# Moving half of the expert hand-over ahead of the last weight unit, and rotating VectorE's expert loop, in a two-layer hybrid decoder step

## The chip, the cores and the metric

The kernel runs on one core of a Trainium2 chip. The metric is device time in microseconds (us). TensorE is the matrix engine, ACT is ScalarE, DVE is VectorE, POOL is GpSimd, SP is the engine that issues the loads of weights.

## What is computed

One inference step of a 2-layer decoder over 256 prompt tokens and 8 sample tokens (264 in all, width 1024), in float32. Layer 0 has a mixer and a dense SwiGLU, layer 1 a mixer and a mixture of experts. The change touches the experts alone:

```python
logits = (t @ router_w).astype(f32)
top_v, top_i = lax.top_k(logits, TOP_K)          # 2 of 8 experts a token
probs = jax.nn.softmax(top_v, axis=-1)
for e in range(N_EXPERTS):
    y = (silu(t @ w1[e]) * (t @ w3[e])) @ w2[e]  # 1024 -> 3584 -> 1024
    out = out + gates[:, e:e + 1] * y
```

## The kernel before

Each engine runs its own instruction stream in the order in which it is written; semaphores tie the streams together. A wait in a stream holds everything written behind it.

**Numbers.** float32 products are made of three matmuls on values split in a high and a low part (`mm3`, L1370 to L1372). The high part is a copy to fp32r by ACT (`hi`, L507), the low part is a subtraction by DVE (`lo`, L795).

**Weights.** Every weight matrix comes in units of 128 x 2048 elements (1 MB). SP loads a unit to one of 6 slots of `raw` as soon as `lo` has read that slot's last unit (semaphore `split`). ACT writes `w_hi`, DVE writes `w_lo`, each with 3 slots; `hi` waits until TensorE has used the unit three places before (`used`), `lo` waits for `hi` (`hi_made`), TensorE waits for `lo` (`split`). A unit is 12 matmuls of 128 x 512.

**Experts.** The tokens of an expert are gathered into a block of 128 slots; one block holds every expert's tokens here. An expert has `EX_STEPS` = 7 steps of 512 hidden columns, and there are 8 experts, so 56 steps of 6 units. Step i takes six units, `EX_BASE + 4` to `EX_BASE + 9`: two halves of w1 and two halves of w3 for step i + 1, then two halves of w2 for step i. TensorE's order in `step` (L1705) is `up_half` with units 4 and 5, `turn(i)` (transposes of the gated values of step i), `up_half` with units 6 and 7, then in step 5 of an expert `turn_slots` (eight transposes of the next expert's tokens, L1656), and `down_half` with units 8 and 9. After step 5 it waits for all of `xg_hi` and `xg_lo`, since step 6 already multiplies the next expert's first w1 units with the new `xg`.

**Hand-over.** `xg` holds the split tokens of an expert, in two halves of four chunks. After `turn_slots` ACT copies them from two PSUM banks (`gather_high(it, half)`, L709), and DVE subtracts (`gather_low(it, half)`, L1258), each half after its high part. In step 5 (`turns` given) both are written behind unit 9. This happens for each of the 8 experts, the last time for a block that may follow.

**Gate.** In each step DVE multiplies `silu` of the w1 product with the w3 product (`gate`, L1274), between `lo` of unit 4 and `lo` of unit 5. It waits for a count of `used`, given as `w3_used`. `used` counts every half that TensorE has finished, 6 a step. For step i the w3 product is done at i x 6 + `FF_USED` + 2; at i = 0 of a block, whose first four units come without a w2 unit, at `FF_USED` + 4.

**The loops.** ACT and TensorE loop over experts 0 to 6 with the body "expert, then step 6" and then do the last expert. DVE does expert 0, and loops over experts 1 to 7 with the body "step 6 of the one before, then expert". In `expert`, DVE has steps 0 to 2 written out, a loop over steps 3 and 4, and step 5.

Of the kernel before, what the change touches and what calls it, by code (L numbers as in the profile page):

```python
# [34 lines left out]
D_FF, D_FFE, EXPERTS = 2816, 3584, 8  # L35
# [14 lines left out]
RAW, SPLIT = 6, 3  # L50
# [7 lines left out]
EX_STEPS = D_FFE // 512  # L58
# [6 lines left out]
FF_USED = 2 * FF_STEPS  # L65
# [14 lines left out]
def trunk(nc, x_prompt, x_sample, state_hgrn, state_lru, state_conv, norm1_g, w_in, lower_bounds,  # L80
# [5 lines left out]
    with ctx:  # L86
# [172 lines left out]
        def unit_of(base, i=0):  # L259

            return base % RAW, base % SPLIT, 16 * (base // RAW + 1) + 16 * i, base + RAW * i
# [225 lines left out]
        def _(act):  # L487
# [11 lines left out]
            def hi(base, i=0, done=None):  # L499

                r, s, lands, u = unit_of(base, i)
                act.wait_ge(landed[r], lands)
                if done is not None:
                    act.wait_ge(*done)
                elif u >= SPLIT:
                    act.wait_ge(*freed(u - SPLIT))
                act.activation(w_hi[:, s, :], raw[:, r, :], ACT.Copy).then_inc(hi_made, 1)  # L507
# [165 lines left out]
            with act.Fori(0, (FF_STEPS - 1) // 2) as i:  # L673
                for k in range(2):
                    s = i * 2 + (k + 1)
                    b = FF_BASE + 2 + 3 * k
# [29 lines left out]
            def gather_high(it, half):  # L706

                act.wait_ge(xg_turned, START + it + 1)
                act.activation(xg[:, 0, 4 * half:4 * half + 4, :],  # L709
                               ps[:, 5 + half, :].rearrange("p (c n) -> p c n", c=4),  # L710
                               ACT.Copy).then_inc(xg_hi, 1)

            def unit(j, i):
                hi(EX_BASE + j, i, (used, i * RAW + (FF_USED + j - SPLIT + 1)))

            def silu(s, w1_used):
                act.wait_ge(used, w1_used)
                act.wait_ge(g_done, START + s)
                act.activation(ex_silu[:, :], ps[:, 0, :], ACT.Silu).then_inc(silu_done, 1)

            def turned_high(s):
                act.wait_ge(g_turned, START + s + 1)
                act.activation(gT[:, 0, :, :].rearrange("p j n -> p (j n)"), ps[:, 2, :],  # L723
                               ACT.Copy).then_inc(gT_hi, 1)

            def step(i, turns=None):


                for j in range(4):
                    unit(4 + j, i)  # L730
                turned_high(i)
                silu(i + 1, i * RAW + (FF_USED + 6))
                unit(8, i)
                unit(9, i)
                if turns is not None:
                    gather_high(turns, 0)
                    gather_high(turns, 1)

            def expert(b, e):
                i = b * BLOCK_STEPS + e * EX_STEPS  # L740
                with act.Fori(1, EX_STEPS - 1) as s:
                    step(i + (s - 1))
                step(i + (EX_STEPS - 2), b * EXPERTS + e + 1)

            def expert_block(b):
                i = b * BLOCK_STEPS
                if isinstance(b, int):
                    gather_high(0, 0)
                    gather_high(0, 1)
                for j in range(3 if isinstance(b, int) else 0, 4):  # L750
                    unit(j, i)
                silu(i, i * RAW + (FF_USED + 2))
                with act.Fori(0, EXPERTS - 1) as e:
                    expert(b, e)
                    step(i + e * EX_STEPS + (EX_STEPS - 1))
                expert(b, EXPERTS - 1)
                unit(4, i + (BLOCK_STEPS - 1))
                unit(5, i + (BLOCK_STEPS - 1))
                turned_high(i + (BLOCK_STEPS - 1))
# [23 lines left out]
        def _(dve):  # L783
# [7 lines left out]
            def lo(base, i=0):  # L791

                r, s, _, u = unit_of(base, i)
                dve.wait_ge(hi_made, u + 1)
                dve.tensor_tensor(w_lo[:, s, :], raw[:, r, :], w_hi[:, s, :].bitcast(F32),  # L795
                                  ALU.subtract).then_inc(split, 1)
# [402 lines left out]
            def make_pick(it, column):  # L1199

                dve.wait_ge(slots_done, START + it)
                for t in range(3):
                    dve.tensor_scalar(pick[:, t, :], iota[:, :],
                                      place[:, t, bass.ds(column, 1)], None, ALU.is_equal
                                      ).then_inc(pick_ready, 1)
# [49 lines left out]
            def gather_low(it, half):  # L1255

                dve.wait_ge(xg_hi, it * 2 + (half + 1))
                dve.tensor_tensor(xg[:, 1, 4 * half:4 * half + 4, :],  # L1258
                                  ps[:, 5 + half, :].rearrange("p (c n) -> p c n", c=4),
                                  xg[:, 0, 4 * half:4 * half + 4, :].bitcast(F32), ALU.subtract  # L1260
                                  ).then_inc(xg_lo, 1)

            def y_out(it, i, half, ahead=4):

                dve.wait_ge(used, i * RAW + (FF_USED + ahead))
                dve.wait_ge(y_free, START + it)
                dve.tensor_copy(y_f[:, 512 * half:512 * half + 512], ps[:, 3 + half, :]
                                ).then_inc(y_ready, 1)

            def gate(s, w3_used):  # L1270
                dve.wait_ge(used, w3_used)
                dve.wait_ge(silu_done, s + 1)
                dve.wait_ge(g_turned, START + s)
                dve.tensor_tensor(ex_g[:, :], ex_silu[:, :], ps[:, 1, :], ALU.mult  # L1274
                                  ).then_inc(g_done, 1)

            def turned_low(s):
                dve.wait_ge(gT_hi, s + 1)
                dve.tensor_tensor(gT[:, 1, :, :].rearrange("p j n -> p (j n)"), ps[:, 2, :],  # L1279
                                  gT[:, 0, :, :].rearrange("p j n -> p (j n)").bitcast(F32),  # L1280
                                  ALU.subtract).then_inc(gT_split, 1)

            def step(i, w3_used, it=None, e=None, turns=None):

                lo(EX_BASE + 4, i)
                gate(i, w3_used)
                lo(EX_BASE + 5, i)
                if it is not None:
                    y_out(it, i, 0)
                lo(EX_BASE + 6, i)  # L1290
                if it is not None:
                    y_out(it, i, 1)
                lo(EX_BASE + 7, i)
                turned_low(i)
                lo(EX_BASE + 8, i)
                if it is not None:
                    make_pick(it + 1, e + 1)
                lo(EX_BASE + 9, i)
                if turns is not None:
                    gather_low(turns, 0)  # L1300
                    gather_low(turns, 1)

            def expert(b, e, w3_used):
                it, i = b * EXPERTS + e, b * BLOCK_STEPS + e * EX_STEPS
                step(i, w3_used, it, e)
                for s in range(1, 3):
                    step(i + s, (i + s) * RAW + (FF_USED + 2))
                slot_tokens(it + 1)
                with dve.Fori(4, EX_STEPS - 1) as s:
                    step(i + (s - 1), (i + (s - 1)) * RAW + (FF_USED + 2))  # L1310
                n = i + (EX_STEPS - 2)
                step(n, n * RAW + (FF_USED + 2), turns=it + 1)

            def expert_block(b):
                i = b * BLOCK_STEPS
                if isinstance(b, int):
                    gather_low(0, 0)
                    gather_low(0, 1)
                for j in range(3 if isinstance(b, int) else 0, 4):
                    lo(EX_BASE + j, i)  # L1320
                expert(b, 0, i * RAW + (FF_USED + 4))
                with dve.Fori(1, EXPERTS) as e:
                    n = i + (e * EX_STEPS - 1)
                    step(n, n * RAW + (FF_USED + 2))
                    expert(b, e, (n + 1) * RAW + (FF_USED + 2))
                n = i + (BLOCK_STEPS - 1)
                lo(EX_BASE + 4, n)
                gate(n, n * RAW + (FF_USED + 2))
                lo(EX_BASE + 5, n)
                turned_low(n)  # L1330
                dve.wait_ge(pick_ready, (b * EXPERTS + EXPERTS) * 3 + 3)
                dve.tensor_scalar(place[:, :, :], place[:, :, :], -float(SLOTS), None, ALU.add
                                  ).then_inc(pos_moved, 1)
                dve.wait_ge(pos_moved, b + 1)
# [449 lines left out]
```

## Time and profile before

| | |
|---|---|
| time of three runs, median (lowest to highest) | 1578.96 us (1576.39 to 1579.0) |
| profiled execution, own time | 1579.0 us |
| profiled execution, span | 1577.3 us |
| TensorE busy | 1508.4 us, 96% |
| DVE busy | 1255.5 us, 80% |
| ACT busy | 958.9 us, 61% |
| POOL busy | 63.8 us, 4% |
| mean granted clock of TensorE | 0.969 |
| expert stage | about 564 to 1548 us |

Busy time is the time in which an engine had an instruction at work. The matmul's duration in a timeline (0.40 us) overlaps with its neighbours'; the pace is the distance between two starts. The granted clock is 1.0 at 2.4 GHz and 0.5 at 1.2 GHz. Times in a timeline are counted from the span's start; a line with xN merges N instructions that follow each other. In a list of waits "A <- B" means that A's engine sat idle until B was done.

### The profile page before, as it was taken

To read this page: it belongs to the slowest core of one execution; us is meant where nothing else is said; L and a number is where in the kernel's file an instruction comes from. 1 tells how busy PE (TensorE), PEld (TensorE's weight loads), DVE (VectorE), ACT (ScalarE), POOL (GpSimd) and SP (SyncE) were. 2 spreads that over 40 slices of the span, in tenths; PEclk is the share of its full clock that TensorE was granted. 3 is DMA by queue.
4 is the path that set the end of the run, shared out by engine and by line. 5 is a ranking of instruction groups with operands and counts; after the bars stand their busy time and mean duration, and the time that the engine had idled before them with its cause. 6 is when DMAs were issued, how large, how long until landed. Compare 5 with 4: busy or idle time off the path is not lost.

```text
span 1577.3 us, 23155 instructions
## 1 busy us (share of the span) xinstructions
PE 1508.4 (96%) x8402; PEld 1304.4 (83%) x8402; DVE 1255.5 (80%) x1228; ACT 958.9 (61%) x803; POOL 63.8 (4%) x63
## 2 busy tenths in 40 slices
PE   6999899998999889999999999999999999999992
PEld 5999899998999878888888888888888888888871
DVE  5886766666686758888888888888888888888885
ACT  4446443434446357676777776776777777677771
POOL 3000100000000100000000000000000000000000
PEclk8998999999998889999999999999999999999996
DMA  9541655544441559999999999999999999999972
GB/s 293 183 134 54 205 194 196 184 161 137 157 134 55 196 168 374 384 350 373 378 357 388 367 360 372 374 354 380 366 364 380 364 365 376 365 368 375 372 265 97
DMA packets 215266, 446.34 MB, mean 283 GB/s; under 512 B 7465, under 2 KB 63201, under 8 KB 214953
## 3 DMA queue, kind: packets, MB, share of 16 engines
q1 hardware_dynamic: 208176, 421.59, 74.6%
q0 software_dynamic: 5904, 21.74, 3.7%
q10 hardware_dynamic: 1136, 2.36, 0.4%
q8 instruction: 31, 0.51, 0.1%
q14 instruction: 19, 0.15, 0.0%
HBM read 433.98 MB, written 11.75 MB: 283 GB/s over the span
## 4 chain that ended last, share of the span: by engine, by line
PE 93%; DVE 4%; DMA 1%; issue 1%; ACT 1%; SPq 0%; DVEq 0%; POOLq 0%
PE ps L1370 27%; PE ps L1371 27%; PE ps L1372 27%; PE ps L1420 2%; PE ps L1683 2%; DVE w_lo L795 1%; PE ps L1500 1%; PE ps L1386 1%; PE ps L1520 1%; PE ps L1614 1%; PE ps L1656 1%; DVE x_tok L1351 0%; PE ps L1509 0%; DVE rstd L813 0%; PE ps L1439 0%
## 5 line engine op out<-in xcount | busy, mean ns | idle before, releaser
L795 DVE TENSOR_TENSOR w_lo<-raw,w_hi 128x2048 fp32r<-128x2048 f32 x401 | 911.6, 2288 | 183.8 <-ACT w_hi L507 176.8
L507 ACT ACTIVATE w_hi<-raw 128x2048 fp32r<-128x2048 f32 x401 | 763.1, 1918 | 243.0 <-PE ps L1372 241.7
L1370 PE MATMUL ps<-w_hi,xg 128*128 128x512 f32 x896 | 359.8, 402 | 2.2 <-ACT xg L709 2.1
L1372 PE MATMUL ps<-w_hi,xg 128*128 128x512 f32 x896 | 354.9, 396 | 0.0
L1371 PE MATMUL ps<-w_lo,xg 128*128 128x512 f32 x896 | 354.9, 396 | 0.0
L1370 PE MATMUL ps<-h_hi,w_hi 128*128 128x264 f32 x736 | 215.9, 293 | 16.8 <-DVE h_lo L822 15.1
L1372 PE MATMUL ps<-h_hi,w_lo 128*128 128x264 f32 x736 | 211.6, 287 | 0.0
L1371 PE MATMUL ps<-h_lo,w_hi 128*128 128x264 f32 x736 | 211.5, 287 | 0.0
L1370 PEld LDWEIGHTS ps<-w_hi,xg 128*128 128x128 f32 x896 | 168.8, 188 | 42.4 <-ACT xg L709 2.3
L1372 PEld LDWEIGHTS ps<-w_hi,xg 128*128 128x128 f32 x896 | 168.8, 188 | 40.8
L1371 PEld LDWEIGHTS ps<-w_lo,xg 128*128 128x128 f32 x896 | 168.9, 189 | 37.5
L1370 PE MATMUL ps<-w_hi,gT 128*128 128x512 f32 x448 | 179.0, 400 | 2.1 <-DVE gT L1279 2.1
L1372 PE MATMUL ps<-w_hi,gT 128*128 128x512 f32 x448 | 177.8, 397 | 0.0
L1371 PE MATMUL ps<-w_lo,gT 128*128 128x512 f32 x448 | 177.8, 397 | 0.0
L1370 PEld LDWEIGHTS ps<-h_hi,w_hi 128*128 128x128 f32 x736 | 141.3, 192 | 18.5 <-issue 16.0
L1371 PEld LDWEIGHTS ps<-h_lo,w_hi 128*128 128x128 f32 x736 | 142.2, 193 | 0.3
L1372 PEld LDWEIGHTS ps<-h_hi,w_lo 128*128 128x128 f32 x736 | 141.4, 192 | 0.0
L1370 PEld LDWEIGHTS ps<-w_hi,gT 128*128 128x128 f32 x448 | 84.6, 189 | 26.5 <-DVE w_lo L795 2.7
L1372 PEld LDWEIGHTS ps<-w_hi,gT 128*128 128x128 f32 x448 | 84.6, 189 | 20.4
L1371 PEld LDWEIGHTS ps<-w_lo,gT 128*128 128x128 f32 x448 | 84.5, 189 | 17.5
L723 ACT ACTIVATE gT<-ps 128x512 fp32r<-128x512 f32 x56 | 33.6, 600 | 74.7 <-PE ps L1683 74.7
L1370 PE MATMUL ps<-ff_hi,w_hi 128*128 128x264 f32 x176 | 50.5, 287 | 0.1
(267 smaller groups left out, 1382.8 us busy)
## 6 DMA issues: line engine op xcount, KB each, us to landing
raw<-in_moe_w_dram SPq DMA_DIRECT2D x336, 1024.0 KB, 7.1
raw<-in_ffn_w_dram SPq DMA_DIRECT2D x33, 1024.0 KB, 5.4
raw<-in_w_in_dram SPq DMA_DIRECT2D x24, 1024.0 KB, 6.1
raw<-in_w_out_dram SPq DMA_DIRECT2D x8, 1024.0 KB, 5.3
hstate<-in_state_hgrn_dram POOLq DMA_DIRECT2D x2, 2048.0 KB, 12.4
out_dram<-hstate POOLq DMA_DIRECT2D x2, 2048.0 KB, 9.3
y_pair<-y_rows POOLq DMA_DIRECT2D x2, 1024.0 KB, 6.2
x_rows<-in_x_prompt_dram SPq DMA_DIRECT2D x1, 1024.0 KB
```

The source lines that it names most:

```text
L507: act.activation(w_hi[:, s, :], raw[:, r, :], ACT.Copy).then_inc(hi_made, 1)
L723: act.activation(gT[:, 0, :, :].rearrange("p j n -> p (j n)"), ps[:, 2, :], ACT.Copy).then_inc(gT_hi, 1)
L795: dve.tensor_tensor(w_lo[:, s, :], raw[:, r, :], w_hi[:, s, :].bitcast(F32), ALU.subtract).then_inc(split, 1)
L1370: pe.matmul(out, l_hi, r_hi, start=start, stop=False)
L1371: pe.matmul(out, l_hi, r_lo, start=False, stop=False)
L1372: return pe.matmul(out, l_lo, r_hi, start=False, stop=stop)
L1386: ins = pe.matmul(ps[:, NORM_BANK[n], 0:T], ones[:, :], sq[:, c, :], start=(c == 0), stop=(c == DC - 1))
L1420: ins = pe.matmul(ps[0:P - half, bank, P * h + half:P * h + P], key[:, h, s:s + P - half], right[:, h, t + half:t + P], start=True, stop=True)
L1500: ins = pe.matmul(ps[:, h, col:col + 1], hstate[:, HEADS * b + h, :], qd[:, h, col:col + 1], start=True, stop=True)
L1520: ins = pe.matmul(ps[:, 5 + b % 3, P * h:P * h + P], v_s[:, h, b:b + 1].broadcast_to([P, P]), ident[:, :], start=True, stop=True)
L1614: ins = pe.matmul(ps[0:n, LOGIT_BANK[t], 0:EXPERTS], hF[:, c, t0:t0 + n], rw[:, c, :], start=(c == 0), stop=(c == DC - 1))
L1683: ins = pe.transpose(ps[:, 2, P * j:P * j + P], ex_g[:, P * j:P * j + P], ident[:, :])
```

## The change

Three edits. On ACT, in the step with `turns`, the first half of `gather_high` goes in front of `unit(9, i)`. On DVE the first half of `gather_low` goes in front of `lo(EX_BASE + 9, i)`. DVE's loop over experts is rotated to the form that ACT and TensorE have: experts 0 to 6 with the body "expert, then step 6", and the last expert behind it. In doing so, the count that the gate of an expert's step 0 waits for becomes `FF_USED + 4` plus 6 per step for every expert; before it was that for expert 0 and `FF_USED + 2` plus 6 per step for the others. TensorE's, SP's and POOL's streams are unchanged.

```diff
@@ ACT: step(i, turns=None)
                 turned_high(i)
                 silu(i + 1, i * RAW + (FF_USED + 6))
                 unit(8, i)
+                if turns is not None:
+                    gather_high(turns, 0)
                 unit(9, i)
                 if turns is not None:
-                    gather_high(turns, 0)
                     gather_high(turns, 1)
@@ DVE: step(i, w3_used, it=None, e=None, turns=None)
                 lo(EX_BASE + 8, i)
                 if it is not None:
                     make_pick(it + 1, e + 1)
+                if turns is not None:
+                    gather_low(turns, 0)
                 lo(EX_BASE + 9, i)
                 if turns is not None:
-                    gather_low(turns, 0)
                     gather_low(turns, 1)
@@ DVE: expert_block(b)
-                expert(b, 0, i * RAW + (FF_USED + 4))
-                with dve.Fori(1, EXPERTS) as e:
-                    n = i + (e * EX_STEPS - 1)
+                with dve.Fori(0, EXPERTS - 1) as e:
+                    n = i + e * EX_STEPS
+                    expert(b, e, n * RAW + (FF_USED + 4))
+                    n = n + (EX_STEPS - 1)
                     step(n, n * RAW + (FF_USED + 2))
-                    expert(b, e, (n + 1) * RAW + (FF_USED + 2))
+                expert(b, EXPERTS - 1, (i + (EXPERTS - 1) * EX_STEPS) * RAW + (FF_USED + 4))
                 n = i + (BLOCK_STEPS - 1)
```

## Rows read from the trace of the kernel before

**Rows 1.** First line of the page: the span.

```profile
span 1577.3 us, 23155 instructions
```

**Rows 2.** Busy time by engine in the expert stage, 569 to 1541 us.

```profile
core 0: us, PE busy (x) PEld busy (x) DVE busy (x) ACT busy (x) POOL busy (x), PEclk, DMA share, GB/s
569.00:1541.00 972.00, 969.24 (x4332) 781.18 (x4331) 846.36 (x534) 697.75 (x463) 36.42 (x16) 1.00 0.99 362
```

**Rows 3.** Waits in the expert stage, with total, number and longest.

```profile
...
ACT w_hi L507 <- PE ps L1372: 190.4, 205, 5.6
DVE w_lo L795 <- ACT w_hi L507: 123.3, 141, 6.7
...
ACT xg L709 <- PE ps L1656: 14.0, 8, 1.8
PEld ps L1370 <- DVE w_lo L795: 3.3, 5, 2.3
...
```

**Rows 4.** Waits of the DMA queue in the same stage.

```profile
SPq L290 <- DVE w_lo L795: 752.9, 327, 32.6
```

**Rows 5.** Timeline of one hand-over, all engines: start, duration, engine, line, operation.

```profile
793.33 3.75 ACT L507 ACTIVATE w_hi<-raw 128x2048 fp32r<-128x2048 f32 x2
...
795.28 4.49 DVE L795 TENSOR_TENSOR w_lo<-raw,w_hi 128x2048 fp32r<-128x2048 f32 x2 [1.32 <-ACT w_hi L507]
...
798.83 1.09 ACT L709 ACTIVATE xg<-ps 128x512 fp32r<-128x512 f32 x2 [1.76 <-PE ps L1656]
...
799.69 1.28 DVE L1258 TENSOR_TENSOR xg<-ps,xg 128x512 fp32r<-128x512 f32 x2
...
799.81 3.74 ACT L507 ACTIVATE w_hi<-raw 128x2048 fp32r<-128x2048 f32 x2
...
801.43 0.40 PE L1370 MATMUL ps<-w_hi,gT 128*128 128x512 f32 x1
...
801.75 2.29 DVE L795 TENSOR_TENSOR w_lo<-raw,w_hi 128x2048 fp32r<-128x2048 f32 x1 [0.78 <-ACT w_hi L507]
...
804.24 0.40 PE L1370 MATMUL ps<-w_hi,xg 128*128 128x512 f32 x1
```

**Rows 6.** Timeline of step 0 of the first expert, DVE and TensorE.

```profile
576.89 0.69 DVE L1274 TENSOR_TENSOR ex_g<-ex_silu,ps 128x512 f32<-128x512 f32 x1 [0.39 <-PE ps L1372]
...
577.49 2.28 DVE L795 TENSOR_TENSOR w_lo<-raw,w_hi 128x2048 fp32r<-128x2048 f32 x1
...
579.25 0.40 PE L1372 MATMUL ps<-w_hi,xg 128*128 128x512 f32 x1
...
579.83 0.50 PE L1370 MATMUL ps<-w_hi,xg 128*128 128x512 f32 x1 [0.18 <-DVE w_lo L795]
...
580.17 0.40 PE L1371 MATMUL ps<-w_lo,xg 128*128 128x512 f32 x1
```

**Rows 7.** DMA issues of the page: size and median time to landing.

```profile
raw<-in_moe_w_dram SPq DMA_DIRECT2D x336, 1024.0 KB, 7.1
```

**Rows 8.** Timeline of step 0 of a later expert, three engines.

```profile
820.24 0.68 DVE L1274 TENSOR_TENSOR ex_g<-ex_silu,ps 128x512 f32<-128x512 f32 x1
...
821.68 1.92 ACT L507 ACTIVATE w_hi<-raw 128x2048 fp32r<-128x2048 f32 x1 [0.88 <-PE ps L1372]
...
824.28 0.40 PE L1370 MATMUL ps<-w_hi,xg 128*128 128x512 f32 x1
```

**Rows 9.** Timeline of TensorE: matmuls after a wait, and one shortly behind.

```profile
40.17 0.39 PE L1370 MATMUL ps<-h_hi,w_hi 128*128 128x264 f32 x1 [1.65 <-ACT key L552]
...
563.88 0.47 PE L1370 MATMUL ps<-w_hi,xg 128*128 128x512 f32 x1 [2.05 <-ACT xg L709]
...
1540.65 0.50 PE L1370 MATMUL ps<-w_hi,gT 128*128 128x512 f32 x1 [2.06 <-DVE gT L1279]
...
1544.36 0.41 PE L1370 MATMUL ps<-w_hi,gT 128*128 128x512 f32 x1
```

**Rows 10.** Busy time by engine and granted clock behind the last of these waits.

```profile
1541.40:1544.80 3.40, 3.40 (x10) 2.70 (x9) 0.00 (x0) 1.49 (x3) 0.00 (x0) 0.56 0.01 2
```

## The prediction

> **What bounds the kernel now.** The span comes first [rows 1]: the profiled execution took 1579.0 us for a span of 1577.3 us, so 1.7 us lie around the span, and 1579.0 is also within 0.04 us of the median of the three runs shown (1578.96). The change touches only the expert stage, so the busy times of that stretch are next [rows 2]: in 972 us TensorE is busy for 969.2, DVE for 846.4, ACT for 697.8, at the full clock. TensorE sets the pace; what its stalls add is added to the time, and what DVE or ACT save is worth nothing. The list of waits of the same stretch [rows 3] says so from the other side: ACT waits 190 us for TensorE, DVE 123 us for ACT, while TensorE's weight loads wait 3.3 us in all for `w_lo`, and no wait of the expert hand-over (`xg`) is charged to TensorE at all. The eight waits of ACT for the eight transposes of `turn_slots` (L1656) give the number of hand-overs inside the stretch: 8. The DMA queue waits for DVE to free a raw slot, not the reverse [rows 4].
>
> I call the six weight units of a step U4 to U9, as `EX_BASE + j` in the code. TensorE takes U4, U5 (w1), U6, U7 (w3), then U8, U9 (w2). ACT's `hi` and then DVE's `lo` must have handled a unit before TensorE may start it. A hand-over lies in step 5 of each expert: after U7 TensorE does the eight transposes, then U8, U9, and then U4 of step 6 already needs the new `xg`.
>
> The timeline of one hand-over is the heart of the case [rows 5]. ACT does hi(U8) and hi(U9) as a pair from 793.33 us, in 3.75 us, well ahead; it then idles 1.76 us until the transposes are done, does both `gather_high` from 798.83, and goes on to the next units at 799.81. DVE does lo(U8), lo(U9) from 795.28 to 799.77, then both `gather_low` to 800.97, then waits 0.78 us for ACT. TensorE starts U9 at 801.43 and U4 at 804.24, without a gap: 12 matmuls in 2.81 us, 0.234 us each. So U9's low part is ready 1.7 us before its turn, and `xg` is whole at 800.97, 3.3 us before its turn. The wait of 1.76 us costs nothing, as no weight unit is queued behind it that TensorE soon wants.
>
> **Part 1: `gather_high(turns, 0)` ahead of `unit(9, i)`.** ACT runs its instructions in order. hi(U9), which now starts about 1.83 us after hi(U8) (at 795.16; the pair lasts 3.75 and one 1.92), is put behind an instruction that can't start before the transposes are done, at 798.83. Two `gather_high` follow each other by about 0.49 us (a pair takes 1.09, and U4's `hi` starts at 799.81), so hi(U9) starts at 799.32 and ends at 801.24. DVE starts a `lo` about 0.02 us after the `hi` (801.75 against 799.81 + 1.92 = 801.73), so lo(U9) runs from 801.26 to 801.26 + 2.29 = 803.55. `gather_low(0)`, ahead of it, needs `gather_high(0)` alone (end near 799.42) and is over by about 800.1: it lies in the wait. TensorE's first matmul follows the end of a `lo` by 0.06 us (577.49 + 2.28 = 579.77, matmul at 579.83 [rows 6]), and the one behind it comes 0.34 us later instead of 0.234 (580.17). U9's second matmul is thus at 803.61 + 0.34 = 803.95, against 801.43 + 0.23 = 801.66 now: 2.29 us late. Nothing covers this: TensorE has nothing else to issue in U9's place. Eight hand-overs of this form: 8 x 2.29 = 18.3 us.
>
> Is it made good afterwards? `gather_high(1)` and U4's `hi` start 801.15 and 801.64, the latter ending at 803.56. DVE does `gather_low(1)` after lo(U9), 0.60 us, and lo(U4) from 804.09 to 806.38; TensorE ends U9 at about 806.5. The gate and lo(U5) follow to 809.2, where TensorE ends U4 near 809.3. Both fit, by 0.1 us or less. So the hand-over is moved by 2.3 us as a whole, with nothing won back: TensorE can't run faster than 0.234 us per matmul. If both miss instead, by the 0.46 us of part 3, a hand-over costs up to 0.9 us more, 7 us in all. lo(U9) also frees a raw slot, at 803.55 instead of 799.77: the load queued for it starts 3.8 us late, takes 7.1 us to land [rows 7], and its unit is wanted a step later, some 17 us on; covered.
>
> **Part 2: `gather_low(turns, 0)` ahead of lo(U9).** Both halves of `xg` are still needed only after U9. `xg` would be whole at about 804.2 where U4 starts at 806.5. By itself this part could cost only if `gather_high` ended after hi(U9), which the order on ACT excludes; I take 0, covered by the wait for hi(U9). It saves nothing either, since nobody waits for `xg` now.
>
> **Part 3: the loop on DVE.** The body now starts with `expert` and ends with step 6. The instructions are the same; what changes is the number that the gate of an expert's step 0 waits for: FF_USED + 4 of that step instead of FF_USED + 2, for experts 1 to 7. Two more counts are U8 and U9 of the step before: the gate now waits until TensorE has ended U9, where it waited for U7. For expert 0 nothing changes: it had this number already. The price is read at a later expert's step 0 [rows 8]: the gate now runs at 820.24, while ACT's `hi` that waits for the end of U9 starts at 821.68. The gate moves there, 1.44 us later. Behind it on DVE stands lo(U5): 0.60 us after the gate's start, as in expert 0 (576.89 to 577.49 [rows 6]), so 822.28 to 824.57; the matmul at 824.63 instead of 824.28, and the second at 824.97 instead of 824.51: 0.46 us. Expert 0 shows the very pattern with the same number waited for [rows 6]: matmuls at 579.25, then 579.83 and 580.17, where 579.48 and 579.71 were due: 0.46 us. After it DVE's other work keeps ahead again. 7 x 0.46 = 3.2 us. The bounds: 0 if DVE's slack covers it, 7 x 1.44 = 10 us if the whole shift came through.
>
> The loop's back edge moves too. The old one lies between the `gather_low` pair, which ends at 800.97, and the lo(U4) at 801.75; the idle time there is put down to ACT, whose `hi` ends 0.02 us before, so the edge shows no price of its own. The new one is followed by step 0, whose gate waits until 821.68 anyway, so up to 1.4 us of it would be hidden: 0. The Trainium skill (Runtime: NRT & Kernel Launch, Instruction fetch mechanics) says that a taken branch to code that isn't on hand stalls for a fetch; the old edge, in that wait of 0.78 us, shows none.
>
> **Part 4: the clock.** A stall in the dense stage is new, and the granted clock can answer to it. Two stalls of this length lie at the ends of the stage [rows 9]: 2.05 us before the matmul at 563.88 and 2.06 us before the one at 1540.65. Both are followed by matmuls at half pace; for the second the view by stretches gives a mean granted clock of 0.56 from 1541.4 to 1544.8 [rows 10], the 1.2 GHz level nearly throughout. A wait of 1.65 us, before the matmul at 40.17, is followed by no fall. The price: from 1540.65 to 1544.36 there are nine matmuls' starts, 3.71 us instead of 9 x 0.234 = 2.10, less 0.11 for the first matmul's late follower: 1.50 us. The new stall of about 2.2 us is as long as these two, but they had other short idle times and transposes right before them, while this one stands behind a full U8. I take a fall at half of the eight: 4 x 1.5 = 6.0 us; none and all eight (12.0) are the ends.
>
> The Trainium skill (TensorE: Matmul & The Clock Gate, Terms) prices throttled time at the share of pulses withheld, here half: 1.7 us for 3.4 us, and four such falls would then be 6.8 us by that page.
>
> **The sum.** 18.3 + 0 + 3.2 + 6.0 = 27.5 us on 1579.0: **1606.5 us**.
>
> **The rivals.**
> - *The clock holds through the stalls.* Only 18.3 + 3.2 = 21.5 us: 1600.5. For it: the dense matmuls right before, and the 1.65 us that did no harm. Against it: the two stalls of 2.05.
> - *It falls nearly every time.* 21.5 + 12.0: 1612.5. For it: both stalls of this length in the trace did it.
> - *DVE doesn't catch up.* lo(U4) or lo(U5) of the following step come late as well, as their margin is 0.1 us: up to 7 us more, 1613.5.
> - *The weight stream is the bound, and the stall is absorbed* (the other side). The stage moves weights at 362 GB/s with the DMA engines 0.99 busy [rows 2]; were the stream the limit, TensorE would have to wait for it anyway and six raw slots (some 17 us of work) would swallow 2.3 us: 1579. It decides if ACT's `hi` is released by landings. Against it: ACT's waits are for TensorE, none for a landing [rows 3], and the queue waits for DVE, 753 us [rows 4].
> - *A gain* would need TensorE to wait now for `xg` or its producers at a hand-over; it doesn't.
>
> **How the numbers follow.** The forecast (three to six falls) 0.50; the clock holds, or falls once or twice, 0.25; seven or eight falls 0.13; DVE doesn't catch up 0.07; the stream absorbs the stall 0.02; anything else, a gain too, 0.03. The range from 1597 (clock held, part 3 without price) to 1615 leaves out about 1.5 in 10. This kernel can tell a change from none from about 0.2%, 3.2 us. Faster 0.01, same 0.02, slower 0.97.
>
> **What would show it.** At each of eight hand-overs: hi(U9) right behind the first `gather_high`, 4.2 us later than before against TensorE's U8; TensorE's weight loads released by `w_lo` after about 2.2 us, eight times, some 18 us in the waits; the gate of steps 0 released by TensorE, seven new waits; stretches at 1.2 GHz between 569 and 1541 us, where the clock is 1.00 now. The forecast fails if TensorE's U9 starts on time after the hand-over, which needs an ACT that passes a waiting instruction, or if the stall lasts but TensorE loses more to its clock than 1.5 us a time.

## Result and profile after

The changed kernel takes 1605.43 us (median of 4 runs, 1604.41 to 1607.35) against 1578.98 us (4 runs) of the kernel before: ratio 1.0171, 95% interval 1.0153 to 1.0188. That is 26.5 us more, by the interval 24 to 30; the forecast was 27.5.

The profiled execution has a span of 1607.5 us and a time of its own of 1609.2 us; to [rows 1] and [rows 2] answer the page's first line and the busy times of the expert stage:

```profile
span 1607.5 us, 23157 instructions
```

```profile
core 0: us, PE busy (x) PEld busy (x) DVE busy (x) ACT busy (x) POOL busy (x), PEclk, DMA share, GB/s
...
569.00:1570.00 1001.00, 982.29 (x4329) 787.61 (x4329) 846.28 (x532) 695.91 (x461) 36.40 (x16) 0.99 0.96 351
```

TensorE was busy for 982.3 of 1001 us where it was for 969.2 of 972. The waits of 569 to 1570 us, with total, number and longest, answer to [rows 3]:

```profile
ACT w_hi L507 <- PE ps L1375: 201.7, 205, 5.6
DVE w_lo L796 <- ACT w_hi L507: 127.3, 156, 6.7
...
ACT xg L709 <- PE ps L1659: 28.6, 8, 3.6
PEld ps L1373 <- DVE w_lo L796: 27.0, 24, 2.5
PE ps L1373 <- DVE w_lo L796: 18.7, 16, 2.0
DVE xg L1259 <- ACT xg L709: 15.1, 8, 1.9
DVE ex_g L1275 <- PE ps L1375: 10.9, 8, 1.5
```

TensorE's matmuls now wait 18.7 us for `w_lo` (16 times, up to 2.0). In the kernel before, from 569 to 1541 us, it was 0.2:

```profile
PE ps L1370 <- DVE w_lo L795: 0.2, 1, 0.2
```

The 18.7 us are eight times 2.02 at the hand-overs, seven times 0.34 and once 0.18 at the gates. The rest of the list changes with them: ACT's eight waits for the transposes have doubled, 14.0 to 28.6 us; and the gate (`ex_g`) waits for TensorE eight times. The second hand-over, the one of [rows 5], all engines in order of time:

```profile
797.67 1.92 ACT L507 ACTIVATE w_hi<-raw 128x2048 fp32r<-128x2048 f32 x1
...
799.62 2.29 DVE L796 TENSOR_TENSOR w_lo<-raw,w_hi 128x2048 fp32r<-128x2048 f32 x1 [1.31 <-ACT w_hi L507]
...
802.89 0.47 PE L1373 MATMUL ps<-w_hi,gT 128*128 128x512 f32 x1
...
803.17 0.60 ACT L709 ACTIVATE xg<-ps 128x512 fp32r<-128x512 f32 x1 [3.58 <-PE ps L1659]
...
803.66 1.91 ACT L507 ACTIVATE w_hi<-raw 128x2048 fp32r<-128x2048 f32 x1
...
803.80 0.69 DVE L1259 TENSOR_TENSOR xg<-ps,xg 128x512 fp32r<-128x512 f32 x1 [1.89 <-ACT xg L709]
...
805.47 0.59 ACT L709 ACTIVATE xg<-ps 128x512 fp32r<-128x512 f32 x1
...
805.60 2.29 DVE L796 TENSOR_TENSOR w_lo<-raw,w_hi 128x2048 fp32r<-128x2048 f32 x1 [1.11 <-ACT w_hi L507]
805.94 3.71 ACT L507 ACTIVATE w_hi<-raw 128x2048 fp32r<-128x2048 f32 x2
807.81 0.68 DVE L1259 TENSOR_TENSOR xg<-ps,xg 128x512 fp32r<-128x512 f32 x1
...
807.95 0.50 PE L1373 MATMUL ps<-w_hi,gT 128*128 128x512 f32 x1 [2.02 <-DVE w_lo L796]
...
808.41 2.28 DVE L796 TENSOR_TENSOR w_lo<-raw,w_hi 128x2048 fp32r<-128x2048 f32 x1
```

TensorE starts U8 at 802.89, which was 798.55: everything is 4.34 us later by then. hi(U9) starts at 803.66, behind the first `gather_high`; it was 795.16 + 4.34 = 799.50, so it is 4.2 us late. lo(U9) ends at 807.89, TensorE's U9 starts at 807.95, idle for 2.02 us before. The prediction's 803.55 and 803.61, plus 4.34, are these two numbers.

The gate of step 0 of expert 2, to [rows 8], and the matmul that waits behind it (experts are counted from 0):

```profile
829.83 1.92 ACT L507 ACTIVATE w_hi<-raw 128x2048 fp32r<-128x2048 f32 x1 [0.88 <-PE ps L1375]
...
829.99 0.69 DVE L1275 TENSOR_TENSOR ex_g<-ex_silu,ps 128x512 f32<-128x512 f32 x1 [1.50 <-PE ps L1375]
...
830.59 2.29 DVE L796 TENSOR_TENSOR w_lo<-raw,w_hi 128x2048 fp32r<-128x2048 f32 x1
...
832.93 0.49 PE L1373 MATMUL ps<-w_hi,xg 128*128 128x512 f32 x1 [0.34 <-DVE w_lo L796]
```

The granted clock of TensorE in the 4.5 us behind the start of U9, for all eight hand-overs (columns: stretch, length, TensorE's busy time, granted clock, DMA share, GB/s):

```profile
682.87:687.37 4.50, 4.50 (x19) 1.00 0.72 237
807.95:812.45 4.50, 4.50 (x13) 0.62 0.71 238
934.54:939.04 4.50, 4.50 (x13) 0.62 0.76 233
1061.14:1065.64 4.50, 4.50 (x19) 1.00 0.80 242
1186.21:1190.71 4.50, 4.50 (x13) 0.62 0.74 249
1312.80:1317.30 4.50, 4.50 (x13) 0.62 0.78 240
1439.41:1443.91 4.50, 4.50 (x13) 0.62 0.73 233
1565.87:1570.37 4.50, 4.50 (x13) 0.62 0.00 0
```

Six of eight show 0.62, the 1.2 GHz level for most of the stretch, and 13 matmuls in it instead of 19.

**Where the 30.2 us are by which the two profiled executions differ.** The `turn_slots` that opens the expert stage comes at 562.01 instead of 560.76: 1.25 us, from ahead of the changed code (the executions profiled for this study have it anywhere from 558.1 to 562.5). From there to U9 of the first hand-over: 2.35 us (120.86 against 118.51). From U9 of the first hand-over to U9 of the eighth: 883.00 us (682.87 to 1565.87) against 855.21 (679.27 to 1534.48), 27.8 us. From there to the last matmul: 11.97 us against 13.15, 1.2 us less. Both kernels have one clock fall in this last part, but TensorE is idle for 1.51 us in it, where it was 0.51 (before the matmul at 1537.96) and then 2.06 [rows 9]. From the last matmul to the end it is 29.6 us in both. Sum: 30.2. A distance between two hand-overs was 122.17 us; it is now 125.07 where the clock held (682.87 to 807.95, 1061.14 to 1186.21) and 126.60 where it fell (934.54 to 1061.14): 2.9 us for stall and gate, 1.5 for a fall.

### The profile page after: what moved, and what is told of

Same layout as the page of the kernel before. It is cut to its first block, busy times and chain, and to the rows that moved or that the text cites. A ratio compares the mean times of both kernels' runs of the same rounds, so it can differ in the third digit from the quotient of the medians.

```text
span 1607.5 us, 23157 instructions
## 1 busy us (share of the span) xinstructions
PE 1520.9 (95%) x8402; PEld 1310.7 (82%) x8402; DVE 1258.0 (78%) x1228; ACT 958.2 (60%) x803; POOL 63.8 (4%) x63
## 4 chain that ended last, share of the span: by engine, by line
PE 90%; DVE 6%; ACT 2%; issue 1%; DMA 1%; DVEq 0%; ACTq 0%; SPq 0%; POOLq 0%
PE ps L1373 27%; PE ps L1374 26%; PE ps L1375 26%; DVE w_lo L796 3%; PE ps L1423 2%; PE ps L1686 2%; PE ps L1503 1%; ACT w_hi L507 1%; PE ps L1389 1%; PE ps L1523 1%; PE ps L1617 1%; PE ps L1659 1%; DVE x_tok L1354 0%; PE ps L1512 0%; DVE rstd L814 0%
## 5 line engine op out<-in xcount | busy, mean ns | idle before, releaser
L1373 PE MATMUL ps<-w_hi,gT 128*128 128x512 f32 x448 | 182.9, 408 | 17.7 <-DVE w_lo L796 16.2
L1375 PE MATMUL ps<-w_hi,gT 128*128 128x512 f32 x448 | 180.8, 404 | 0.0
L1373 PEld LDWEIGHTS ps<-w_hi,gT 128*128 128x128 f32 x448 | 86.4, 193 | 45.7 <-DVE w_lo L796 21.8
L1375 PEld LDWEIGHTS ps<-w_hi,gT 128*128 128x128 f32 x448 | 86.6, 193 | 20.9
```

The costliest lines, as they stand in the source:

```text
L1373: pe.matmul(out, l_hi, r_hi, start=start, stop=False)
L1375: return pe.matmul(out, l_lo, r_hi, start=False, stop=stop)
```

## Experiments

All stand against the kernel before, in runs on the same chip. e1 to e4 tell the parts of the change apart.

**e1: the two moves alone**, on ACT and DVE, with DVE's loop as before.

> The two moves alone, DVE's loop and the gate's count as before. In-order theory (ACT's hi of unit 9 stands behind a gather that waits for the transposes): eight stalls of TensorE by 2.29 us, 18.3 us, no stall at the gates of steps 0; with a clock fall of 1.5 us after about half of them some 25 us in all, 1604 us (1597 without any fall, 1609 with eight). Rival, the rotated loop costs something beyond its gate: then this one is more than 3.2 us below the full change.

1603.28 us, ratio 1.0164 (1.0151 to 1.0178): 24.7 us. The trace has eight idle times of 2.01 or 2.02 us before U9, none before U5 beyond expert 0's, and a clock fall behind six of the eight:

```profile
PE ps L1372 <- DVE w_lo L796: 16.3, 9, 2.0
...
DVE ex_g L1275 <- PE ps L1374: 0.4, 1, 0.4
```

The first two hand-overs, between which the clock held:

```profile
678.85 0.50 PE L1372 MATMUL ps<-w_hi,gT 128*128 128x512 f32 x1 [2.01 <-DVE w_lo L796]
...
803.34 0.50 PE L1372 MATMUL ps<-w_hi,gT 128*128 128x512 f32 x1 [2.02 <-DVE w_lo L796]
```

Their distance is 124.49 us (124.47 at the other pair with the clock held), 2.30 to 2.32 over the 122.17 of the kernel before, and 0.6 below the 125.07 of the full change. The full change's 26.5 us are 1.8 us more than e1's 24.7, but the intervals of the two overlap widely; what the third edit costs is read from e2 and e3.

**e2: DVE's loop rotated, nothing moved.** The third hunk of the diff.

> DVE's loop rotated with its new count, nothing moved. Gate theory: seven stalls of 0.46 us, 3.2 us, 1582.2 us, no clock fall, since the stall is short. Rival, DVE's slack covers the later gate: 1579. Rival, the back edge costs a code fetch at its new place: beyond 1583, and the lo behind it starts late without a wait for another engine.

**e3: the count alone.**

```diff
-                    expert(b, e, (n + 1) * RAW + (FF_USED + 2))
+                    expert(b, e, (n + 1) * RAW + (FF_USED + 4))
```

> The old loop with FF_USED + 4 in the place of FF_USED + 2 for the gate of step 0 of experts 1 to 7, nothing else. Gate theory: the same 3.2 us as the rotation with its count, 1582.2 us. If the rotation itself costs anything, this one is faster than the rotation by that.

e2: 1584.46 us, ratio 1.0037 (1.0023 to 1.0051), 5.9 us. e3: 1582.93 us, ratio 1.0031 (1.0020 to 1.0043), 4.4 us. Both are more than the 3.2 us expected, and e2 lies beyond the 1583 us that were named as the first sign of a costly back edge. The traces say that it isn't one. The profiled execution of e2 enters the expert stage at 562.49 us, that of e3 at 560.54, ahead of the changed code; from there to the end e2 takes 1020.45 us and e3 1020.64, where the kernel before takes 1016.50. Within the stage they agree as well: from the gate stall of expert 1 to that of expert 2 it is 122.77 us in e2 (704.48 to 827.25) and 122.76 in e3 (702.38 to 825.14), where a hand-over distance of the kernel before is 122.17. So the count costs 0.60 us an expert in the loop, 4.0 to 4.1 us in all, and rotating the loop adds nothing that these traces show. From the start of the stage to the end, e1 takes 24.8 us more than the kernel before (1041.30), the full change 28.9 (1045.44), with six clock falls behind hand-overs in both: the moves and the count add up. TensorE's idle time is 0.34 us, not the 0.18 of expert 0 in the kernel before [rows 6]; one of each, from e3:

```profile
579.61 0.50 PE L1370 MATMUL ps<-w_hi,xg 128*128 128x512 f32 x1 [0.18 <-DVE w_lo L795]
```

```profile
825.14 0.50 PE L1370 MATMUL ps<-w_hi,xg 128*128 128x512 f32 x1 [0.34 <-DVE w_lo L795]
```

What stood out: in e3, where expert 0 lies ahead of the loop, the first idle time is 0.18 us and the seven in the loop are 0.34; in e2, where expert 7 lies behind the loop, the last is 0.18 and the seven in the loop, expert 0 among them, are 0.34. In the loop DVE's gate starts 0.16 us later after its release.

**e9: the late wait last.** On top of e3:

```diff
             def gate(s, w3_used):
-                dve.wait_ge(used, w3_used)
                 dve.wait_ge(silu_done, s + 1)
                 dve.wait_ge(g_turned, START + s)
+                dve.wait_ge(used, w3_used)
```

> The count-only kernel with the gate's three waits in another order: the one on used, which is the late one, comes last, behind those on silu_done and g_turned. Theory: in the loop the two waits behind the late one cost the 0.16 us by which the gate starts later than in expert 0; TensorE's idle time before unit 5 of step 0 goes from 0.34 to 0.18 us in experts 1 to 7, 1.1 us in all, about 1581.5 to 1582 us. Rival, it is the wait on a register's value itself, or the longer wait, that costs: it stays at 0.34 us and about 1583 us.

1582.51 us, ratio 1.0021 (1.0012 to 1.0030), 3.5 us over the kernel before. The same matmul of the same expert:

```profile
826.31 0.50 PE L1370 MATMUL ps<-w_hi,xg 128*128 128x512 f32 x1 [0.18 <-DVE w_lo L795]
```

All seven have gone from 0.34 to 0.18 us, and the distance from 122.76 to 122.63; the total lies 0.5 us above the 1581.5 to 1582 expected. So it was the two waits behind the late one that cost the 0.16 us. In the loop their numbers come from registers; in expert 0 of e3, ahead of the loop, the same order of waits reads 0.18, so the order alone is not enough. Expert 0, ahead of the loop, reads 0.28 us in this execution instead of 0.18, which is not explained. The runs alone (4.4 against 3.5 us) would not separate the two kernels; the trace does.

**e4: `gather_low(0)` alone** ahead of lo(U9).

> Only DVE's gather_low(0) ahead of lo of unit 9; ACT as before. The prediction priced this move at 0, behind the wait for ACT's hi. Alone it has no such cover: DVE would wait for gather_high(0) until 799.42 on the old timeline, lo of unit 9 would run from 800.04 to 802.33, and TensorE's second matmul of unit 9 comes at 802.73 instead of 801.66: 1.07 us, eight times 8.6 us, 1587.6 us, with no clock fall after a stall so short. Rival, the move is free as such: 1579.

1585.14 us, ratio 1.0042 (1.0028 to 1.0055), 6.6 us. DVE and TensorE at the second hand-over:

```profile
802.06 0.69 DVE L1258 TENSOR_TENSOR xg<-ps,xg 128x512 fp32r<-128x512 f32 x1 [1.90 <-ACT xg L709]
...
802.67 2.28 DVE L795 TENSOR_TENSOR w_lo<-raw,w_hi 128x2048 fp32r<-128x2048 f32 x1
...
805.01 0.50 PE L1371 MATMUL ps<-w_hi,gT 128*128 128x512 f32 x1 [0.81 <-DVE w_lo L795]
```

The distance between hand-overs is 123.25 us (805.01 to 928.26), 1.08 more than before, as worked out. The clock held behind all eight, and also behind the idle time of 2.07 us at the end of the stage, where it fell in the kernel before, which gives about 1.5 us back: 8.6 - 1.5 = 7.1. From the start of the stage to the end the profiled execution takes 1023.61 us, 7.1 more than the kernel before. The rival, that the move is free as such, is wrong.

**e5: `gather_high(0)` alone** ahead of hi(U9).

> Only ACT's gather_high(0) ahead of hi of unit 9; DVE as before. In-order theory: the stall of 2.29 us as in the full change, and then both gather_low lie between lo of unit 9 and lo of unit 4, which ends 0.5 us after TensorE has ended unit 9: 0.6 us more, 2.89 in all, eight times 23.1 us, with half of the clock falls (6 to 7 us) about 1609 us. Rival, the second stall is hidden: as the moves together, 1604 us.

1607.12 us, ratio 1.0179 (1.0162 to 1.0196), 28.8 us, where about 1609 us was expected. With the clock held a hand-over costs 2.90 us (the distance from 682.96 to 808.03 is 125.07), as worked out. The second stall, before U4 of step 6, is there, but only at the three hand-overs behind which the clock held; the first of them:

```profile
682.96 0.50 PE L1371 MATMUL ps<-w_hi,gT 128*128 128x512 f32 x1 [2.01 <-DVE w_lo L796]
...
686.36 0.50 PE L1371 MATMUL ps<-w_hi,xg 128*128 128x512 f32 x1 [0.33 <-DVE w_lo L796]
```

Where the clock fell, TensorE took longer over U9 and lo(U4) was in time, and the distances are those of e1 (126.00). So beside the first move the second one has a small worth: it takes 0.6 us off a hand-over whose clock holds. Without the first it costs 1.1.

**e7: both halves ahead** of U9 on both engines, a stronger dose.

> Both halves of gather_high ahead of hi of unit 9 and both of gather_low ahead of lo of unit 9; old loop. In-order theory: hi starts one more gather later, 0.49 us: a stall of 2.78 us, eight times 22.2 us, with half of the clock falls about 1608 us; no second stall. Rival, the time of the gathers is covered and only the wait counts: the stall stays at 2.29 us.

1609.20 us, ratio 1.0194 (1.0177 to 1.0211), 30.9 us. Both gathers run from 803.42, hi(U9) from 804.39, and TensorE is idle for 2.50 or 2.51 us at each of the eight, 0.49 more than in the changed kernel; the distance with the clock held is 124.96 us (683.73 to 808.69), 2.79 over the 122.17. The clock fell behind seven.

```profile
803.42 1.09 ACT L709 ACTIVATE xg<-ps 128x512 fp32r<-128x512 f32 x2 [3.58 <-PE ps L1656]
...
804.39 5.52 ACT L507 ACTIVATE w_hi<-raw 128x2048 fp32r<-128x2048 f32 x3
...
808.69 0.59 PE L1370 MATMUL ps<-w_hi,gT 128*128 128x512 f32 x1 [2.51 <-DVE w_lo L795]
```

**e6: the same moves, with an earlier release.** TensorE does the transposes between U6 and U7; the second `gather_high` waits for U7 itself, as U7 still reads that half of `xg`.

```diff
@@ TensorE: step, on top of e1
                 up_half(b0 + 2, i, 1, 0)
+                if turns is not None:
+                    turn_slots(turns)
                 up_half(b0 + 3, i, 1, 1)
...
-                if turns is not None:
-                    turn_slots(turns)
@@ ACT: step
                 unit(9, i)
                 if turns is not None:
+                    act.wait_ge(used, i * RAW + (FF_USED + 8))
                     gather_high(turns, 1)
```

> Both moves, but TensorE does the eight transposes between units 6 and 7, and gather_high(1) waits until unit 7 is used; old loop. In-order theory: the cost of the moves is the wait for the transposes, not the gather of 0.5 us; done 2.8 us earlier, hi of unit 9 ends at about 798.4 and lo at 800.8, ahead of TensorE's turn at 801.4: no stall, no clock fall, 1579 us. Rival, the moved work itself is what costs (ACT and DVE short of time at the hand-over): still 10 us or more above 1579.

1578.01 us, ratio 0.9999 (0.9990 to 1.0008): the whole cost is gone, with the moved instructions where the change put them. The second hand-over:

```profile
794.27 1.03 PE L1659 MATMUL ps<-ident,xg_tok 128*128 128x128 f32 x8
794.59 2.29 DVE L797 TENSOR_TENSOR w_lo<-raw,w_hi 128x2048 fp32r<-128x2048 f32 x1 [1.31 <-ACT w_hi L507]
...
795.34 0.60 ACT L709 ACTIVATE xg<-ps 128x512 fp32r<-128x512 f32 x1 [0.78 <-PE ps L1659]
...
795.83 1.91 ACT L507 ACTIVATE w_hi<-raw 128x2048 fp32r<-128x2048 f32 x1
...
797.77 2.29 DVE L797 TENSOR_TENSOR w_lo<-raw,w_hi 128x2048 fp32r<-128x2048 f32 x1 [0.30 <-ACT w_hi L507]
797.93 0.40 PE L1373 MATMUL ps<-w_hi,gT 128*128 128x512 f32 x1
```

ACT waits 0.78 us instead of 3.58, hi(U9) starts at 795.83, and lo(U9) is over at 800.06 while TensorE is in U8 (12 matmuls from 797.93). There is no idle time of TensorE over 0.1 us between 580 and 1539 us.

**e8: the end of the stage.** The kernel before, with the last half step of DVE in another order, since [rows 9] show a gap there.

```diff
-                lo(EX_BASE + 4, n)
                 gate(n, n * RAW + (FF_USED + 2))
-                lo(EX_BASE + 5, n)
+                lo(EX_BASE + 4, n)
                 turned_low(n)
+                lo(EX_BASE + 5, n)
```

> The kernel before, with the last half step of DVE in another order: gate, lo of unit 4, turned_low, lo of unit 5. The idle 2.06 us of TensorE at 1540.65 and the clock fall behind it lie behind turned_low, which stands behind lo of unit 5. The idle time should fall to about 1.3 us, and the 0.5 us before the transposes should go: 1.3 us less, and 1.5 us more if the clock holds: 1576.2 to 1577.7 us. Rival, the fall comes all the same: 1577.7.

1579.00 us, ratio 1.0002 (0.9992 to 1.0012): no gain, where 1576.2 to 1577.7 was expected. The gap shrank from 2.06 to 1.51 us (1.3 was worked out), and no matmul behind it was slow, but DVE then came late to the end:

```profile
1540.66 0.47 PE L1370 MATMUL ps<-w_hi,gT 128*128 128x512 f32 x1 [1.51 <-DVE gT L1279]
...
1546.10 0.40 PE L1372 MATMUL ps<-w_hi,gT 128*128 128x512 f32 x1
1547.05 0.69 DVE L1267 COPY y_f<-ps 128x512 f32<-128x512 f32 x1 [4.25 <-PE ps L1372]
1549.53 0.69 DVE L1267 COPY y_f<-ps 128x512 f32<-128x512 f32 x1 [1.79 <-issue]
```

TensorE's last matmul starts at 1546.10, where it was 1547.63, in an execution that entered the stage 1.3 us later: 2.8 us won. But between the two copies of `y_f`, which were back to back before, DVE stands for 1.79 us in which it waits for no other engine. What it does there wasn't tried. A candidate, not shown: between the last instruction of the expert block and these copies the program loads a value and branches on it, and DVE was idle there for 6.0 to 7.6 us in the ten other executions but for 4.25 in this one, so steps of its instruction stream that are hidden elsewhere may show here. So no version of this study beats the kernel before beyond the interval; the stage runs at TensorE's pace.

## Why the prediction was right, and where it missed

By its own steps:

- **TensorE bounds the stage, the moves' stall is not made good: right.** The stage grew by what TensorE's stalls and slow matmuls are.
- **Part 1, 2.29 us each, eight times: right.** e1, which has no gate stall, gives 2.30 to 2.32 us a hand-over with the clock held, and 122.17 + 2.30 + 0.60 (the gate, below) = 125.07 is the distance in the changed kernel. e6 shows that the price is the wait for the transposes and not the work moved; e7 that a second gather ahead adds its own 0.49 us.
- **No second stall at lo(U4), on 0.1 us of margin: right**, and e5 shows how near it was.
- **Part 2 at 0: right in the whole**, for the reason given, that the wait for hi(U9) covers it. Alone it costs 1.1 us a hand-over (e4).
- **Part 3, 0.46 us, seven times: the mechanism right, the size too small.** An expert's gate costs 0.60 us in the loop. The step at fault read DVE's release from ACT's row (821.68), and from expert 0, which lay ahead of the loop. ACT's `hi` has its late wait last; the gate has two more waits behind it. With the late wait last (e9) an expert costs 122.63 - 122.17 = 0.46 us, the forecast's figure. The step also missed what the place of an expert's code does: in the changed kernel experts 0 to 6 are in the loop and read 0.34 us of idle time, expert 7 lies behind it and reads 0.18. Six times 0.60, once 0.46 and 0.16 for expert 0 make 4.2 us: 1 us more than forecast.
- **The back edge at 0: right** (e2 against e3, 0.01 us a round). The Trainium skill's fetch stall behind a taken branch (Runtime: NRT & Kernel Launch, Instruction fetch mechanics) would be a further cost at each round; no trace here shows one at either place of the edge. Whether its target had to be fetched, no run shows.
- **Part 4, a fall behind half of the stalls at 1.5 us: price right, number low in the profiled execution.** 126.60 - 125.07 = 1.53 us; it fell six times, the upper end of the three to six of the forecast. As the kernel before has one at the end of the stage, which the changed one doesn't have behind its last gap, five were added: 7.7 us instead of 6.0. The Trainium skill's rule (TensorE: Matmul & The Clock Gate, Terms), which prices throttled time by the share of pulses withheld, gives an estimate of 1.7 us for such a fall. The measured 1.53 is below it and near the 1.50 of the rows.
- **The end of the stage, taken as unchanged: missed.** TensorE is idle there for 1.1 us less than before (1.51 against 0.51 and 2.06).

The total is in part luck. In the profiled executions, from the start of the stage to the end, the change costs 28.9 us: 18.4 for the stalls, 4.2 for the gates, 7.7 for the falls, less 1.1 at the end, is 29.2. The forecast's 27.5 had two of these terms too small and one left out, and the timed runs came out lower than the profiled one, for a reason that isn't shown (below).

Of the rivals, that the clock holds is out for the profiled execution (six falls), and that it falls nearly every time as well, though by one fall only; that the weight stream absorbs the stall is out, as 2.02 us of idle time came eight times and stayed in the span while the DMA engines' share fell from 0.99 to 0.96; DVE's catching up held.

**What stays open.** The median of the four timed runs is 3.8 us below the profiled execution (1609.2). Two fewer clock falls, or a stage that starts earlier, would give it; these runs have no trace, so it is not shown. Their mean granted clock was 0.966 or 0.967 where the profiled one had 0.965; a fall of 3.4 us at half the clock lowers the mean of 1607 us by 0.001, by estimate, so fewer falls would fit. But the kernel before reads anything from 0.967 to 0.971 without any of these stalls. Open, too, is what decides whether the clock falls behind a stall of 2.02 us.

## What to carry to other kernels

Before an instruction is moved ahead of another in an engine's stream, read when it is released, not how long it takes: 0.6 us of copying cost 2.3 us, because its release came 3.6 us after the engine was free and a weight unit stood behind it. If the early place is wanted, move the release first (e6), and compare the result with the unchanged kernel, since an engine that isn't the bound has nothing to win. When a loop is rotated, compare the counts that its waits ask for: a stronger count is a change of its own (4 us here). Where several waits with numbers from registers stand before an instruction on the path, try the late one last (0.16 us a time here).

## What the runs showed of the hardware

- TensorE's clock fell from 2.4 to 1.2 GHz behind none of eight idle times of 0.82 us (e4), behind 17 of 24 of 2.02 us (6 in the changed kernel, 6 in e1, 5 in e5) and behind seven of eight of 2.51 us (e7), each of them in otherwise dense work (granted clock 0.97 to 1.00 over the 6 us up to the first matmul behind it). A fall cost about 1.5 us. A fall never followed the first hand-over of an execution in the changed kernel, e1, e5 and e7; why is open. Behind an idle time of 2.04 to 2.07 us at the end of the stage it fell in five of six executions (the kernel before, e2, e3, e6 and e9) and held in e4.
- Two further waits behind a late one cost 0.16 us when their numbers came from registers in a loop (0.34 against 0.18 us of idle time, seven times each in e3 and e9).
